# Splitting two more weight chunks into high and low parts, leaving three quarters whole, in a hybrid convolutional decoder step

## The chip, the cores and the metric

The kernel runs on the 8 NeuronCores of one Trainium2 chip, the same program on every core. The metric is the device time of the slowest core in microseconds (us). Times below are of whole runs; a span is the time of one profiled execution from its first to its last instruction on one core.

## What is computed

One layer on 1024 prompt tokens (with 16 meta tokens in front) and 8 sample tokens; `D_MODEL` = 1024. The reference, cut to its core:

```python
z = rmsnorm(h, norm_g)
proj = jnp.einsum('btd,de->bte', z, w_in)
a_val, a_glu, a_gate, b_h, b_c, b_b, b_gate, m_a, m_b = jnp.split(proj, SPLIT_IDX, axis=-1)
u_a = a_val * jax.nn.sigmoid(a_glu)
c_a, new_buf_a = causal_dwconv(buf_a, u_a, conv_a_w)          # width 31
c_a = layernorm(c_a + conv_a_b.astype(c_a.dtype), ln_a_g, ln_a_b)
y_a = jax.nn.silu(c_a) * jax.nn.silu(a_gate)
u_b = b_c * b_h
c_b, new_buf_b = causal_dwconv(buf_b, u_b, conv_b_w)          # width 3
y_b = b_b * c_b * jax.nn.silu(b_gate)
merged = (jax.nn.sigmoid(m_a) * jnp.einsum('btc,cd->btd', y_a, w_pa)
          + jax.nn.sigmoid(m_b) * jnp.einsum('btc,cd->btd', y_b, w_pb))
h = h + jnp.einsum('btd,de->bte', merged, w_out)
```

A final rmsnorm and the new convolution states are outputs too. Everything is float32.

## The kernel before, in words

Each core takes 128 own prompt tokens, the 30 before them, and one sample token; it reads all weights. Channels lie on the 128 partitions, in 8 blocks (`K` = 8), tokens in the free dimension. Each of the twelve 1024x1024 weight matrices is cut in two chunks of 512 columns (2 MB): `CHUNKS` is the order in which they are loaded and used. SP copies them in halves of 1 MB into `ring`, which holds four chunks; the copy into a slot waits until its old half has been used (line 243 behind lines 234 to 242).

PE handles a chunk in one of two ways. *Unsplit* (`tile`, line 757): four tiles of 128 output channels, the weights stationary and 129 to 159 tokens moving, in plain fp32, which the profile shows as two matmul records per block, so 64 a chunk. *Split* (`split_chunk`, line 776; kinds `ma`, `pa`, `out`): tokens stationary, 512 weight columns moving, so that tokens lie on the output's partitions. Weights and tokens are each written as a high part in fp32r and the rest (low): `high_part` on ScalarE (line 344), `low_part` on GpSimd (line 280), a quarter chunk at a time, into `w_high` and `w_low` with room for `PARTS` = 6 quarters; `stationary_high` on ScalarE (line 347) and `stationary_low` on VectorE (line 544) for the tokens. Three matmuls per block (high x high, low x high, high x low), 24 a chunk.

A split chunk holds no column for the sample token. VectorE makes that product itself: `sample_product` (lines 574, 577) multiplies a weight block by the token's value per partition and accumulates 128x512 in PSUM, eight times a chunk; `turn_products` and `add_products` (lines 583, 589) transpose and reduce it, and PE sums over partitions (`sum_sample`, line 800).

The tiles leave PSUM on ScalarE (kinds in `ON_ACT`) or VectorE, four banks in turn. Of branch A, taps of the convolution are multiplied on ScalarE and added on GpSimd, or run on VectorE (line 485); VectorE joins them (`channel_sums`), removes the mean (`mean_off`), sums the squares (`square_sums`) and normalises (`normalise`, lines 622, 624), PE forming the channel means. At the end `mix_a` (tokens on partitions) is turned by PE into `conv_sum` (`turn`, line 810), VectorE adds it to `mix_b` (`merge`, line 550) and the result is split for `out`. Each engine runs its program in order; what is queued behind a waiting instruction waits too.

## Time and profile before

| | |
|---|---|
| runs shown | 191.37 and 192.8 us, median 192.09 |
| the profiled execution | 191.78 us, span of its slowest core (core 0) 189.8 |
| spans of the eight cores | 186.1 to 189.8 us |
| busy on core 0 | PE 178.9 us (94%), weight loads 171.9, VectorE 143.1 (75%), GpSimd 89.8 (47%), ScalarE 84.2 (44%) |
| chain that ended last | PE 80%, DMA 11%, VectorE 2% |
| read from HBM | 52.32 MB, DMA engines busy until about 165 us |

In the profile PE is TensorE's matmuls, PEld its weight loads, DVE VectorE, ACT ScalarE, POOL GpSimd, SP the engine that issues most copies. A row of the timeline begins with the start and the duration in us; what stands in square brackets is idle time of the engine ahead of the row, and what ended it.

### The profile page before, as it was taken

Reading aid. Unit: us, or ns where it says so; the run is one execution under the profiler, and the core shown is the slowest. Engines: PE = TensorE matmul, PEld = TensorE weight load, DVE = VectorE, ACT = ScalarE, POOL = GpSimd, SP = SyncE. Lnnn points to the kernel's source line nnn. Section 1 sums busy time; section 2 is a strip of 40 time slices with the busy share of each in tenths; the row PEclk is TensorE's granted clock in tenths of the full one; section 3 lists DMA queues with packets and bytes.
Section 4 is the critical chain, followed back from the end, with each engine's and each line's share of the span. In section 5 each row is a group of like instructions: output and inputs, shape, how many; then the busy total and the mean of one; then the engine's idle time right before and its main releaser. Section 6 shows DMA issues by size and latency. Waiting matters only on the chain.

```text
span 189.8 us, 3604 instructions; the slowest of 8 cores (186.1 to 189.8 us)
## 1 busy us (share of the span) xinstructions
PE 178.9 (94%) x1354; PEld 171.9 (91%) x1354; DVE 143.1 (75%) x348; ACT 84.2 (44%) x198; POOL 89.8 (47%) x67
## 2 busy tenths in 40 slices
PE   7599999999999999999999999999999999699960
PEld 7599999999999999999999999898898998598850
DVE  0627189588999999996346999799937935999972
ACT  3205004591993694200153885575526504443132
POOL 5000000292365583030200695998945942998930
PEclk9879999999999999999999999999999999999995
DMA  5999999999999999999999999999999999700003
GB/s 144 234 323 295 342 326 324 342 335 323 349 330 332 345 323 328 344 335 311 316 340 344 326 340 314 313 332 302 330 299 332 332 298 338 278 10 0 0 3 111
DMA packets 8513, 53.35 MB, mean 281 GB/s; under 512 B 1072, under 2 KB 1328, under 8 KB 2608
## 3 DMA queue, kind: packets, MB, share of 16 engines
q1 hardware_dynamic: 8208, 52.59, 84.8%
q10 hardware_dynamic: 288, 0.52, 0.7%
q8 instruction: 11, 0.18, 0.4%
q14 instruction: 6, 0.05, 0.1%
HBM read 52.32 MB, written 0.79 MB: 280 GB/s over the span
## 4 chain that ended last, share of the span: by engine, by line
PE 80%; DMA 11%; issue 2%; DVE 2%; ACT 1%; SPq 1%; ACTq 0%; DVEq 0%
PE bank L772 67%; PE bank L789 12%; DMA ring<-w_halves 7%; DMA ring<-w_first 4%; DVE dot_bank L577 1%; SPq L249 0%; ACT z L441 0%; ACT sq L436 0%; PE stat L755 0%; DVE z L539 0%; DVE mix_a L536 0%; SPq L250 0%; PE conv_sum L810 0%; ACT st_z L355 0%; PE stat L800 0%
## 5 line engine op out<-in xcount | busy, mean ns | idle before, releaser
L772 PE MATMUL bank<-z,ring 128*128 128x129 f32 (+2 forms) x960 | 112.9, 279 | 0.0
L772 PEld LDWEIGHTS bank<-z,ring 128*128 128x128 f32 x960 | 112.3, 190 | 0.0
L280 POOL TENSOR_TENSOR w_low<-ring,w_high 128x1024 fp32r<-128x1024 f32 x24 | 59.4, 2506 | 24.9 <-ACT w_high L344 24.9
L485 DVE SCALAR_TENSOR_TENSOR conv_sum<-ua,cst,conv_sum 128x128 f32<-128x128 f32 x160 | 42.8, 348 | 0.0
L291 POOL TENSOR_TENSOR tap_sum<-tap_sum,gate_a 128x512 f32<-128x512 f32 x10 | 12.1, 1208 | 40.3 <-ACT gate_a L373 39.5
L344 ACT ACTIVATE w_high<-ring 128x1024 fp32r<-128x1024 f32 x24 | 24.4, 1050 | 9.6 <-DMA ring<-w_halves 9.6
L772 PE MATMUL bank<-gate_b,ring 128*128 128x129 f32 x128 | 15.2, 275 | 0.0
L772 PEld LDWEIGHTS bank<-gate_b,ring 128*128 128x128 f32 x128 | 14.8, 191 | 0.2
L291 POOL TENSOR_TENSOR tap_sum<-tap_sum,sq 128x512 f32<-128x512 f32 x8 | 10.7, 1342 | 6.1 <-ACT sq L373 5.9
L373 ACT ACTIVATE gate_a<-ua,cst 128x128 f32<-128x128 f32 x40 | 13.1, 392 | 0.3 <-POOL tap_sum L291 0.2
L789 PE MATMUL bank<-w_high,st_z 128*128 128x512 f32 x32 | 13.0, 405 | 0.0
L297 POOL TENSOR_TENSOR gate_b<-conv_b,gate_b 128x129 f32<-128x129 f32 x8 | 3.6, 459 | 19.4 <-ACT gate_b L327 11.5
L789 PE MATMUL bank<-w_low,st_z 128*128 128x512 f32 x32 | 12.6, 395 | 0.0
L789 PE MATMUL bank<-w_high,st_z_low 128*128 128x512 f32 x32 | 12.6, 394 | 0.0
L772 PE MATMUL bank<-xg,ring 128*128 128x159 f32 x64 | 10.6, 330 | 2.0 <-DMA ring<-w_first 2.0
L772 PEld LDWEIGHTS bank<-xg,ring 128*128 128x128 f32 x64 | 10.3, 216 | 2.2 <-DMA ring<-w_first 2.2
L373 ACT ACTIVATE sq<-ua,cst 128x128 f32<-128x128 f32 x32 | 10.6, 392 | 1.0 <-POOL tap_sum L291 0.8
L577 DVE SCALAR_TENSOR_TENSOR dot_bank<-ring,z,dot_bank 128x512 f32<-128x512 f32 x14 | 10.5, 754 | 0.5
L327 ACT ACTIVATE gate_b<-bank 128x129 f32<-128x129 f32 x8 | 2.2, 280 | 18.2 <-PE bank L772 17.7
L524 DVE TENSOR_TENSOR ua<-bank,sig 128x159 f32<-128x159 f32 x8 | 2.6, 324 | 7.8 <-PE bank L772 7.8
L789 PEld LDWEIGHTS bank<-w_low,st_z 128*128 128x128 f32 x32 | 6.0, 188 | 1.5
L789 PEld LDWEIGHTS bank<-w_high,st_z_low 128*128 128x128 f32 x32 | 6.0, 188 | 1.3
(127 smaller groups left out, 191.5 us busy)
## 6 DMA issues: line engine op xcount, KB each, us to landing
ring<-w_halves SPq DMA_DIRECT2D x46, 1024.0 KB, 13.8
ring<-w_first SPq DMA_DIRECT2D x4, 512.0 KB, 9.1
x<-x_t SPq DMA_DIRECT2D x1, 640.0 KB, 5.8
bh<-tail_in SPq DMA_DIRECT2D x1, 512.0 KB, 8.4
ub<-tail_in SPq DMA_DIRECT2D x1, 512.0 KB, 11.5
state_t<-state ACTq DMA_DIRECT2D x1, 256.0 KB, 9.2
y_t<-z ACTq DMA_DIRECT2D x1, 256.0 KB, 2.6
y_t<-z SPq DMA_DIRECT2D x1, 256.0 KB, 2.7
```

The costliest lines, as they stand in the source:

```text
L280: G.tensor_tensor(w_low[:, n % PARTS, :, :], raw(n), w_high[:, n % PARTS, :, :].bitcast(F32), ALU.subtract)\
L291: G.tensor_tensor(tap_sum[:, js, :], tap_sum[:, js, :], tap_prod[i % 2][:, js, :], ALU.add).then_inc(tap_added, 1)
L297: G.tensor_tensor(gate_b[:, j, :], conv_b[:, j, :], gate_b[:, j, :], ALU.mult).then_inc(gated_ready, 1)
L327: A.activation(dst[:, columns(j)] if kind in SPLIT else dst[:, j, :], psum(t), func).then_inc(act_emptied, 1)
L344: A.activation(w_high[:, n % PARTS, :, :], raw(n), ACT.Copy).then_inc(w_high_ready, 1)
L373: A.activation((tap_prod[i % 2] if i else tap_sum)[:, j, :], ua[:, j, i:i + OWN], ACT.Copy, scale=const(j, C_WA + i))\
L485: V.scalar_tensor_tensor(out=out, in0=u, scalar=const(j, C_WA + i), in1=acc, op0=ALU.mult, op1=ALU.add).then_inc(conv_step, 1)
L524: V.tensor_tensor(ua[:, j, :], psum(t), sig[:, j, :], ALU.mult).then_inc(dve_emptied, 1)
L577: V.scalar_tensor_tensor(out=acc, in0=w, scalar=one_token, in1=acc, op0=ALU.mult, op1=ALU.add).then_inc(step, 1)
L772: last = T.matmul(psum(t), plain(c, q)[:, k, :], src[:, k, src.shape[2] - width(t):], start=(k == 0), stop=(k == K - 1))
L789: last = T.matmul(psum(t), rows[:, k, :], w[:, n % PARTS, k % KQ, :], start=(k == 0 and i == 0), stop=(k == K - 1 and i == 2))
```

## The change

`mb 0` (first half of the gate of branch B in the mixture) and `pb 0` (first half of branch B's projection) become split chunks too, so eight of 24 chunks are. They move earlier in `CHUNKS`: `mb 0` behind `bb 0`, `pb 0` behind `bb 1`; `agate`, `ma` and `pa` follow in a new order. Three quarters of `out` (`WHOLE`) are no longer split: PE multiplies `merged` by the raw quarter in fp32, 512 columns at a time, with no high and low parts. The first half of the mixture now joins with tokens on partitions (`mix_b_rows`), so that only its sum is turned; `merged` holds the second half alone. ScalarE makes four of the eight products of `out 1` for the sample token (`last_products`), GpSimd adds them in three steps, VectorE adds the result. The tables of which part and which product follows which tile are written anew.

```diff
-SPLIT = ("ma", "pa", "out")
+SPLITS = [("mb", 0), ("pb", 0), ("ma", 0), ("ma", 1), ("pa", 0), ("pa", 1), ("out", 0), ("out", 1)]
 CHUNKS = [("glu", 0), ("val", 0), ("glu", 1), ("val", 1), ("bh", 0), ("bc", 0), ("bh", 1), ("bc", 1),
-          ("bgate", 0), ("bb", 0), ("bgate", 1), ("bb", 1), ("agate", 0), ("agate", 1), ("ma", 0), ("mb", 0),
-          ("ma", 1), ("mb", 1), ("pa", 0), ("pb", 0), ("pa", 1), ("pb", 1), ("out", 0), ("out", 1)]
+          ("bgate", 0), ("bb", 0), ("mb", 0), ("bgate", 1), ("bb", 1), ("pb", 0), ("agate", 0), ("ma", 0),
+          ("agate", 1), ("ma", 1), ("mb", 1), ("pa", 0), ("pa", 1), ("pb", 1), ("out", 0), ("out", 1)]
+WHOLE = {(("out", 0), 3), (("out", 1), 2), (("out", 1), 3)}
...
+            LOW_AFTER = {1: (0,), 2: (1,), 3: (2, 3)}
             for j in range(K):
                 wait_emptied(pool, AT["bgate", j])
                 G.tensor_tensor(gate_b[:, j, :], conv_b[:, j, :], gate_b[:, j, :], ALU.mult).then_inc(gated_ready, 1)
+                for n in LOW_AFTER.get(j, ()):
+                    low_part(n)
...
+            for n, (dst, src) in enumerate(((0, 1), (2, 3), (0, 2))):
...
+                G.tensor_tensor(last_prod[dst], last_prod[dst], last_prod[src], ALU.add).then_inc(last_added, 1)
...
+                if (kind, j) == ("bb", PER):
+                    act.wait_ge(taps_joined, 1)
+                    wait_emptied(act, AT["bb", PER - 1])
+                    stationary_high(st_yb, yb, 0, yb_high)
+                if (kind, j) == ("bb", K - 1):
+                    wait_emptied(act, AT["bb", K - 1])
+                    stationary_high(st_yb, yb, 1, yb_high)
...
+            def last_products(ks):
+                for k in ks:
...
+                    A.activation(last_prod[k], quarter_of(OUT1, k // KQ)[:, k % KQ, :], ACT.Copy, scale=merged_s[:, k:k + 1])\
+                        .then_inc(last_multiplied, 1)
...
                     V.tensor_tensor(mix_a[:, columns(j)], psum(t), mix_a[:, columns(j)], ALU.mult).then_inc(dve_emptied, 1)
+                    if j == 0:
+                        wait_emptied(dve, t)
+                        V.tensor_tensor(mix_a[:, columns(0)], mix_a[:, columns(0)], mix_b_rows[:, :], ALU.add).then_inc(rows_merged, 1)
...
+            def part_sample_b():
+                js = tiles_of(0)
+                dve.wait_ge(sample_summed, PB0 + 1)
+                dve.wait_ge(mix_s_ready, QUARTERS)
+                for s in range(QUARTERS):
+                    V.tensor_tensor(quarter(part_bs, s, js), sample_quarter(PB0, s), quarter(mix_bs, s, js), ALU.mult)\
+                        .then_inc(part_bs_ready, 1)
...
+                if (kind, j) == ("bb", PER):
                     square_sums()
+                    stationary_low(st_yb_low, st_yb, yb, 0, yb_high, yb_low)
                 if (kind, j) == ("bb", K - 1):
...
+                    stationary_low(st_yb_low, st_yb, yb, 1, yb_high, yb_low)
                     normalise()
...
+                    if (r, k // KQ) in SPLIT_PARTS:
...
+                    else:
+                        if k % KQ == 0:
+                            wait_loaded(pe, c, k // KH)
+                        if kind == "out":
+                            pe.wait_ge(merged_ready, k // 2 - 1)
+                        rows = {"ma": z[:, k, HALO:HALO + OWN], "pa": ya[:, k, 0:OWN], "out": merged[:, k - PER, :]}[kind]
+                        last = T.matmul(psum(t), rows, quarter_of(r, k // KQ)[:, k % KQ, :], start=(k == 0), stop=(k == K - 1))
...
+                if (kind, j) == ("agate", K - 2):
+                    pe.wait_ge(part_bs_ready, QUARTERS)
+                    sum_sample(MA0)
```

Three places in the order of the engines' programs. First, VectorE around the tiles `bb 4` to `bb 7` (each emptied into `gate_b`, which is `yb`); `conv_a` holds branch A, `dot_bank` the sample products. Before:

```order
L613 TENSOR_TENSOR conv_a<-conv_a,stat 128x1032 [waits mean_done]
L530 TENSOR_TENSOR gate_b<-bank0,gate_b 128x129 [waits gated_ready,tile_done]
L530 TENSOR_TENSOR gate_b<-bank1,gate_b 128x129 [waits gated_ready,tile_done]
L618 TENSOR_REDUCE var_sum<-sq 128x129 [waits c_squared]
L530 TENSOR_TENSOR gate_b<-bank2,gate_b 128x129 [waits gated_ready,tile_done]
```

And now, in the same place:

```order
L590 TENSOR_TENSOR gate_b<-bank1,gate_b 128x129 [waits gated_ready,tile_done]
L649 SCALAR_TENSOR_TENSOR dot_bank<-ring,gate_b,dot_bank 128x512 [waits dot_step1,dve_emptied] x2
L711 TENSOR_REDUCE var_sum<-sq 128x129 [waits c_squared]
L610 TENSOR_TENSOR st_yb_low<-gate_b,st_yb 128x512 [waits yb_high]
L590 TENSOR_TENSOR gate_b<-bank2,gate_b 128x129 [waits gated_ready,tile_done]
L649 SCALAR_TENSOR_TENSOR dot_bank<-ring,gate_b,dot_bank 128x512 [waits dot_step1,w_loaded3,dve_emptied]
L590 TENSOR_TENSOR gate_b<-bank3,gate_b 128x129 [waits gated_ready,tile_done]
L649 SCALAR_TENSOR_TENSOR dot_bank<-ring,gate_b,dot_bank 128x512 [waits dot_step1,dve_emptied]
L590 TENSOR_TENSOR gate_b<-bank0,gate_b 128x129 [waits gated_ready,tile_done]
L610 TENSOR_TENSOR st_yb_low<-gate_b,st_yb 128x512 [waits yb_high]
L715 RECIPROCAL rstd<-std 128x129 [waits std_ready]
L717 TENSOR_TENSOR conv_a<-conv_a,rstd 128x1032 [waits rstd_ready]
```

Between the tiles now stand products of `pb 0` and the two subtractions that make `st_yb_low`.

Second, VectorE behind `pb 0`'s and `ma 0`'s products, now; the four rows on 32 partitions are `part_sample_b`, for which PE waits ahead of `agate 6`:

```order
L723 TENSOR_TENSOR conv_a<-conv_a,gate_a 128x516 [waits act_emptied,swished]
L662 STREAM_TRANSPOSE dot_turned<-dot_bank 128x512 [waits dot_ready,dot_step0]
L610 TENSOR_TENSOR st_ya_low<-conv_a,st_ya 128x512 [waits ya_high]
L668 TENSOR_REDUCE dot_part<-dot_turned 128x16 [waits sample_summed,dot_turn]
L676 TENSOR_TENSOR part_bs<-stat,mix_bs 32x4 [waits mix_s_ready,sample_summed]
L676 TENSOR_TENSOR part_bs<-stat,mix_bs 32x4 x3
```

The wait of PE that it feeds, in PE's program (two tiles of `agate`, the sample sum, the next tile):

```order
L853 MATMUL bank0<-z,ring 128x129 [waits act_emptied]
L853 MATMUL bank0<-z,ring 128x129 x7
L886 MATMUL stat<-dot_part,quarters 128x16 [waits dot_ready,part_bs_ready]
L853 MATMUL bank1<-z,ring 128x129 [waits act_emptied,w_loaded1]
L853 MATMUL bank1<-z,ring 128x129 x7
```

Neither `part_bs` nor a sample sum inside `agate` was there before.

Third, VectorE where it empties `pa 1` into `mix_a`, for which the second turning waits. Before:

```order
L574 TENSOR_SCALAR dot_bank<-ring,merged_s 128x512 [waits dot_turn,w_loaded4,merged_s_ready]
L558 TENSOR_TENSOR st_z_low<-merged,st_z 128x256 [waits m_high]
L577 SCALAR_TENSOR_TENSOR dot_bank<-ring,merged_s,dot_bank 128x512 [waits dot_step0,merged_s_ready] x3
L536 TENSOR_TENSOR mix_a<-bank3,mix_a 128x512 [waits act_emptied,tile_done]
L533 TENSOR_TENSOR mix_b<-bank0,mix_b 128x129 [waits act_emptied,tile_done]
```

And now:

```order
L599 TENSOR_TENSOR mix_a<-bank0,mix_a 128x512 [waits act_emptied,tile_done]
L602 TENSOR_TENSOR mix_a<-mix_a,mix_b_rows 128x512 [waits dve_emptied]
L662 STREAM_TRANSPOSE dot_turned<-conv_sum 128x512 [waits dot_ready,dot_step1]
L599 TENSOR_TENSOR mix_a<-bank1,mix_a 128x512 [waits act_emptied,tile_done]
L690 TENSOR_TENSOR part_s<-stat,mix_as 32x4 [waits mix_s_ready,sample_summed]
L690 TENSOR_TENSOR part_s<-stat,mix_as 32x4 x3
L683 TENSOR_TENSOR merged_s<-part_s,part_bs 128x4 [waits part_bs_ready,part_s_ready]
L668 TENSOR_REDUCE dot_part<-dot_turned 128x16 [waits sample_summed,dot_turn]
L646 TENSOR_SCALAR dot_bank<-ring,merged_s 128x512 [waits dot_turn,w_loaded4,merged_s_ready]
```

The products of `out` stood ahead of the emptying of `pa 1`; they now stand behind it.

## Rows read from the trace of the kernel before

**Rows 1.** Spans of the cores: core, us from first to last instruction, granted clock

```profile
core 0: 189.8 us, clock 0.980
core 3: 188.9 us, clock 0.984
```

**Rows 2.** Chain that ended last, in order of time: start us, us, what

```profile
95.23 0.22 PE stat L755 x2
95.45 7.15 PE bank L772 x64
...
117.12 5.61 PE bank L789 x24
122.72 0.13 PE stat L800 x2
...
183.44 0.70 DVE z L539
```

**Rows 3.** Who waited for whom: engine, line, releaser, us in total, times, longest

```profile
PE bank L772 <- DMA ring<-w_first: 2.0, 1, 2.0
...
PE conv_sum L810 <- DVE mix_a L536: 1.9, 1, 1.9
```

**Rows 4.** Stretches: length, busy us (instructions) of each engine, clock, DMA share, GB/s

```profile
8.00:12.00 4.00, 3.68 (x16) 3.68 (x17) 2.48 (x2) 0.00 (x0) 0.00 (x0) 0.57 1.02 318
12.00:16.00 4.00, 4.00 (x31) 4.00 (x31) 0.84 (x1) 1.25 (x2) 0.00 (x0) 1.00 0.95 297
...
164.00:168.00 4.00, 2.12 (x19) 2.04 (x19) 3.66 (x10) 2.60 (x3) 4.00 (x3) 1.00 0.25 104
...
102.80:183.40 80.60, 78.72 (x549) 71.95 (x547) 66.01 (x98) 40.98 (x72) 60.27 (x25) 1.00 0.77 251
```

**Rows 5.** Timeline of VectorE from 99 us: start us, us, engine, line, operation

```profile
99.07 0.29 DVE L530 TENSOR_TENSOR gate_b<-bank,gate_b 128x129 f32<-128x129 f32 x1 [1.49 <-PE bank L772]
99.27 2.02 DVE L618 TENSOR_REDUCE var_sum<-sq 128x129 f32<-128x1032 f32 x1
...
106.09 3.32 DVE L624 TENSOR_TENSOR conv_a<-conv_a,rstd 128x1032 f32<-128x1032 f32 x1
109.33 4.77 DVE L577 SCALAR_TENSOR_TENSOR dot_bank<-ring,z,dot_bank 128x512 f32<-128x512 f32 x6
...
114.89 0.69 DVE L589 TENSOR_REDUCE dot_part<-dot_turned 128x16 f32<-128x512 f32 x1
...
121.40 2.88 DVE L544 TENSOR_TENSOR st_ya_low<-conv_a,st_ya 128x512 fp32r<-128x512 f32 x1
...
125.64 1.41 DVE L544 TENSOR_TENSOR st_ya_low<-conv_a,st_ya 128x512 fp32r<-128x512 f32 x1
...
165.23 0.68 DVE L536 TENSOR_TENSOR mix_a<-bank,mix_a 128x512 f32<-128x512 f32 x1
...
166.03 0.71 DVE L597 TENSOR_TENSOR part_s<-stat,mix_as 32x4 f32<-32x4 f32 x4
```

**Rows 6.** GpSimd's low parts: one in the timeline; all, by line (ns min/median/max)

```profile
105.95 2.37 POOL L280 TENSOR_TENSOR w_low<-ring,w_high 128x1024 fp32r<-128x1024 f32 x1 [9.87 <-ACT w_high L344]
...
L280 POOL TENSOR_TENSOR w_low<-ring,w_high x24: 2356/2398/3352, 106.0 to 177.9; 128x1024 fp32r<-128x1024 f32 x24
```

**Rows 7.** Timeline of ScalarE from 116 us, columns as in rows 5

```profile
116.87 0.63 ACT L347 ACTIVATE st_ya<-conv_a 128x512 fp32r<-128x512 f32 x1 [1.22 <-DVE conv_a L630]
...
124.05 1.28 ACT L327 ACT_TABLE_LOAD   x1
125.35 0.60 ACT L327 ACTIVATE mix_a<-bank 128x512 f32<-128x512 f32 x1
...
162.59 2.00 ACT L344 ACTIVATE w_high<-ring 128x1024 fp32r<-128x1024 f32 x2 [1.16 <-DMA ring<-w_halves]
```

**Rows 8.** DMA issues from 110 to 130 us: count, KB each, median us to landing

```profile
ring<-w_halves SPq DMA_DIRECT2D x6, 1024.0 KB, 9.2
```

**Rows 9.** Costliest groups of the page: busy us, mean ns of one, idle before

```profile
L291 POOL TENSOR_TENSOR tap_sum<-tap_sum,gate_a 128x512 f32<-128x512 f32 x10 | 12.1, 1208 | 40.3 <-ACT gate_a L373 39.5
```

More of the change, by code:

```diff
@@ L63 @@
 PARTS = 6
+SPLIT_PARTS = [(r, q) for r in range(len(SPLITS)) for q in range(4) if (SPLITS[r], q) not in WHOLE]
 ACT_TAPS = 10
@@ L409, in _ @@
+                if (kind, j) in (("pb", K - 2), ("pb", K - 1)):
+                    merged_high(j - PER)
+                if (kind, j) == ("pb", K - 1):
+                    last_products(range(PER))
                 if (kind, j) == ("bh", 0):
@@ L722, in _ @@
[L722 to L730 removed]
+                if (kind, j) == ("pb", PER + 1):
+                    part_sample(1)
+                if (kind, j) in (("pb", K - 3), ("pb", K - 1)):
+                    merge(j // 2)
+                if (kind, j) == ("pb", K - 2):
+                    merged_low(2)
@@ new lines, in _ @@
+                if (kind, j) == ("pb", K - 1):
+                    merged_low(3)
+                for r, k in PRODUCTS_LAST.get((kind, j), ()):
+                    sample_product(r, k)
+            turn_products(OUT0)
+            sample_product(OUT1, 5)
+            add_products(OUT0)
+            empty(AT["out", 0])
+            sample_product(OUT1, 6)
+            sample_product(OUT1, 7)
+            turn_products(OUT1)
+            add_products(OUT1)
+            empty(AT["out", 1])
+            dve.wait_ge(sample_summed, OUT1 + 1)
```

332 lines of the change are left out of this document (174 added, 158 removed).

## The prediction

> **What bounds the kernel now.** I read the spans of the cores first: the slowest is core 0, and core 3 is 0.9 us behind it [rows 1], so what core 0 alone loses is worth no more than 0.9 us until core 3 has lost it too. The profiled execution took 191.78 us for a span of 189.8, so 2.0 us lie around the span; the median of the runs shown is 192.09. The chain of work that ended last, in order of time, is one long run of TensorE: four tiles of an unsplit chunk (64 matmul records) take 7.15 us, a split chunk (24 records, 512 columns wide) 5.61 us, a sample sum 0.13 us, until the last residual addition starts at 183.44 [rows 2]. Both kinds move 2 MB of weights. Then I read what PE waits for: apart from the first weights (2.0 us) only one wait is left, 1.9 us at the second turning of `mix_a` [rows 3]; there VectorE emptied the tile `pa 1` only at 165.23 [rows 5], behind sample products of `out`. Between 102.8 and 183.4 PE is busy 78.7 of 80.6 us, VectorE 66.0, GpSimd 60.3, ScalarE 41.0, at a granted clock of 1.00 [rows 4]. So time is saved by less work on PE, as long as VectorE and GpSimd, which have 14 and 20 us to spare, still hand it its operands.
>
> **PE's work.** Two chunks, `mb 0` and `pb 0`, go from unsplit to split: 2 x (7.15 - 5.61) = 3.08 us less [rows 2]. Three quarters of `out` go the other way: six stationary blocks of three records at 5.61/24 = 234 ns give way to plain fp32, which no row shows 512 wide. An unsplit record of 129 columns takes 7.15 us/64 = 112 ns; scaled by 512/129 it is 443 ns, two of them per block. A quarter is then 4 x 443 = 1.77 us against 1.40. From below: no dearer than a split quarter, 0 more; from above, two passes of a split record, 468 ns, 0.47 more. The scaled value is nearest in kind, so +0.37 per quarter, +1.1 us. Two more sample sums exist (8 for 6); six for five lie ahead of the last tile, +0.13, and the one behind it lies beside the last addition. Net: -1.85 us.
>
> **The wait that goes.** `pa 1` now stands right behind `pa 0`, and VectorE empties it ahead of the first products of `out` (third pair of order rows); the turning needs it only after `pb 4`, 1.8 us later. I take the whole 1.88 us off; with what core 3 allows, 0.9 is the lower end. Floor so far: 191.78 - 1.85 - 1.88 = 188.05 us.
>
> **A new wait at `pb 0`.** PE now needs the low part of `yb` (`st_yb_low`), made by two new subtractions on VectorE. PE's own times follow from the chain: `bb 4` began at 95.45, so `bgate 4` at 88.08 is where `mb 0` now starts; it ends at 93.69, `bgate 4` to `7` with the channel mean at 101.06, one sample sum, `bb 4` is ready at 103.0, `bb 7` and the variance at 108.6, and the fifth block of `pb 0`, which waits for the second subtraction, is due at 111.4. VectorE from 103.0: empty `bb 4` 0.2 (the distance between its row and the next), two products at 0.80 (4.77/6), the sums of squares 2.0, first subtraction x1, then `bb 5`, a product, `bb 6`, a product: 2.0 [rows 5]. It comes to `bb 7` at 108.8 + x1, 0.29 later ScalarE copies the high half in 0.63 [rows 7], and the second subtraction ends at 109.7 + x1 + x2. The wait is x1 + x2 - 1.7. Behind it VectorE has the normalisation and the next products, so PE and VectorE slip together. No row shows x with 512 columns of `yb`; the nearest are the same subtraction of `ya`, 2.88 and 1.41 us, while GpSimd made low parts without pause, and 0.68 for one of equal size with an operand in PSUM [rows 5]. Ends: 2 x 0.68, no wait; 2 x 2.88, 4.1 us. GpSimd starts the four low parts of `pb 0` at about 102 and is done near 112 (2.40 each, [rows 6]), so the first subtraction lies in their midst (mean of the rows, 2.15) and the second at their end (1.41): 1.9 us.
>
> The rows show why these two numbers differ: the normalising product started 0.14 us after a low part of 2.37 us and ended 1.1 us after that part, in all 3.32 [rows 5, 6]. The Trainium skill, page SBUF — State Buffer, section Who interferes with whom, states that a VectorE instruction with two SBUF inputs and a GpSimd instruction that reads SBUF exclude each other for a whole instruction. By that rule, with which these rows agree, x is 0.68 plus what is left of one part, up to 3.05, and the wait is between 0 and 4.4 us: the rule speaks against putting these subtractions here.
>
> **Two smaller new waits.** Ahead of `agate 6` PE waits for `part_bs` and then sums `ma 0`. From the end of `ma 0`: ScalarE's `mix_a` 0.60 and the copy of `ya` 0.63 [rows 7], the subtraction x, the reduction 0.69, four small products 0.71 [rows 5], with hand-overs 2.7 + x, against two tiles of PE, 3.58. With x from 0.68 to 2.88 the wait is 0 to 2.0; 1.41 gives 0.5. Then GpSimd: the eight parts of `pa` start when ScalarE has copied the second half of `ya` and then made the first high part, about 3.4 us after PE starts `ma 1` (VectorE has six products, 4.8 us, and the gating from `part_bs` on, PE two tiles, 3.6 us, up to `ma 1`). 8 x 2.40 = 19.2 ends 22.6 us behind that start, with one exclusion of 0.7 23.3; PE reaches the last quarter of `pa 1` after three split chunks less one quarter, one unsplit one and two sums, 22.8. The wait is 0 to 1.2 (two exclusions); I take 0.3, since one half-met exclusion is likeliest.
>
> **What I cost at nothing.** Five more table loads on ScalarE (1.28 each, [rows 7]) lie in its idle half; the one nearest to PE stands between `mb 0` and `bgate 4`, whose bank PE wants again four tiles later. Without that cover each is up to 1.28. The four last products on ScalarE (like its copies 0.63 each) and the two additions on GpSimd that follow the last of them (1.21 each, [rows 9]) take about 5 us from the last copy of `merged`; VectorE needs as long for the six products and the transpose, reduction and residual addition ahead of its own addition. Uncovered, 1.21 us. The weights: the ring's slots of `pb 0` are freed by its last product, which now stands behind the normalisation, so SP issues one copy about 2 us later than before. Copies landed 9.2 us after issue [rows 8] where 1.05 MB at about 310 GB/s [rows 4] need 3.4, so two stand ahead of it and the stream does not stop. ScalarE still waited for `out`'s weights at 162.59 [rows 7], 9 us ahead of PE's use; a PE that is 1 to 4 us earlier leaves 5. Should the stream end later, every us counts.
>
> **Sum.** 188.05 + 1.9 + 0.5 + 0.3 = 190.75, so 190.7 us, 0.7% under the median.
>
> **Rivals.**
> 1. *No new wait.* VectorE meets GpSimd between two parts. For it: 0.68 needs no luck beyond phase. Against: four parts run without pause. 188.05, up to 189.3 with one of the waits.
> 2. *VectorE becomes the bound.* The stretch loses 3.7 us, VectorE gains there some 7.5 us (two subtractions 4, two more products 1.6, one transpose and reduction 1.4, small ones): 73.5 of 76.9. If half of its 14.6 us of idle time [rows 4] stays because its order makes it wait, its end is where it was: 191.8. It decides if VectorE comes to `bb 7` later than 111.5.
> 3. *The clock falls after the new wait; this one ends slower than before.* After PE's 2.0 us without weights the clock was 0.57 from 8 to 12 us, with 16 records in 4 us for 31 in the next 4, a loss of 1.9 us; after the 1.88 us at 164 it stayed at 1.00 [rows 3, 4]. If a wait of 1.9 us at `pb 0` does what the first did, 190.7 + 1.9 = 192.6. It decides with that wait at 2 us or above. The Trainium skill, page Perfetto Trace Analysis, section Matmul Optimizations, states that the matmul engine scales its power with use and wants matmuls back to back; the trace agrees at 8 us and not at 164.
> 4. *All subtractions meet a whole low part*: 188.05 + 4.1 + 2.0 + 1.2 = 195.3.
>
> **How the numbers follow.** Forecast (one to three us of waits, 189.3 to 191.5) 0.48; rival 1 0.20; rival 2 0.16; rival 3 0.11; rival 4 0.05. The price of the unsplit quarters moves all by -1.1 to +0.3, the wait that goes by +1.0. The range 188.2 to 192.8 leaves out about half of rival 1's lower part, rival 4 and a part of rival 3. A measurement of this kernel can tell about 2%: faster means under 188.25, slower over 195.93. Faster 0.10 (rival 1 with cheap quarters), slower 0.04, within 2% 0.86.
>
> **What would show it.** The chain should have split chunks of 5.61 us in place of two of 7.15, unsplit quarters of about 1.77, and the wait for `mix_a` at the second turning gone. The waits list should have PE waiting for `st_yb_low` for about 1.9 us near 111, and for `part_bs` near 133; VectorE's two `st_yb_low` rows should sum to about 3.6 us. The forecast is wrong if PE waits for nothing there (then near 188), if the granted clock drops behind the wait, or if PE waits for weights.

## The result and the profile after

| | before | changed |
|---|---|---|
| median of the runs | 192.22 us | 194.39 us |
| ratio, with 95% interval | 1 | 1.011 [1.008, 1.014] |
| the profiled execution | 191.78 us | 192.89 us, the quickest of its runs |
| span of the slowest core | 189.8 us (core 0) | 191.1 us (core 2) |

The changed kernel is 1.1% slower, within 2% and yet clear of no change; I had forecast 190.7 us, 0.7% faster. One run of the changed kernel, at 216 us, was disturbed and is left out of the ratio; so are such runs below, five of the seven of `e4_products_first` among them. Line numbers in this part are the changed kernel's (in the experiments up to eight more, in `e8_vector_products` up to 15 fewer). Cores, as in [rows 1]:

```profile
core 0: 188.3 us, clock 0.997
core 1: 190.0 us, clock 0.989
core 2: 191.1 us, clock 0.987
```

One stretch tells where the time went. It runs from the start of `bgate 4` (before) or `mb 0` (after), the first place at which the two programs differ on TensorE, to the end of `out`. First core 0 before, then core 2 after; columns as in [rows 4]:

```profile
88.00:183.40 95.40, 93.52 (x681) 86.75 (x680) 73.55 (x106) 44.45 (x78) 62.12 (x29) 1.00 0.80 263
```

```profile
88.10:184.90 96.80, 92.81 (x600) 80.84 (x598) 85.73 (x123) 54.26 (x90) 72.36 (x35) 1.00 0.78 258
```

TensorE works 0.7 us less and stands still 4.0 us instead of 1.9: together the 1.4 us by which the stretch is longer. VectorE gained 12 us of busy time here; time in which a step is held up counts as busy. The waits of TensorE on core 2 after, columns as in [rows 3]:

```profile
PE stat L886 <- DVE dot_part L668: 2.6, 2, 2.0
...
PE bank L871 <- issue: 1.1, 1, 1.1
...
PE bank L871 <- DVE st_yb_low L610: 0.2, 1, 0.2
```

The first row holds two waits for a sample sum's reduction: 0.60 ahead of `agate 3` (the sum of `pb 0`) and 2.02 ahead of the second turning (the sum of `pa 1`). The other two are the wait at `pb 0`: 1.15 at its first block, where VectorE's first subtraction ended at 110.14 and TensorE went on at 110.24 (the row names no releaser), and 0.23 at its fifth, behind the second subtraction. These are 4.0 us. The old wait of [rows 3] is gone by name and stands 0.6 us further on under another.

The chain that ended last on core 2 of the changed kernel begins with what held that sum (start, us, what):

```profile
163.76 0.06 DVE merged_s L683
...
163.96 1.78 issue
165.74 0.68 DVE dot_part L668
166.42 0.14 issue
166.55 0.37 PE stat L886 x2
...
176.96 1.72 PE bank L879 x4
```

and the timeline of VectorE on that core shows the late steps themselves, with the low parts of GpSimd that ran beside two of them behind it:

```profile
107.27 2.87 DVE L610 TENSOR_TENSOR st_yb_low<-gate_b,st_yb 128x512 fp32r<-128x512 f32 x1
...
112.76 0.69 DVE L610 TENSOR_TENSOR st_yb_low<-gate_b,st_yb 128x512 fp32r<-128x512 f32 x1 [0.70 <-ACT st_yb L384]
...
115.44 3.46 DVE L717 TENSOR_TENSOR conv_a<-conv_a,rstd 128x1032 f32<-128x1032 f32 x1
...
159.32 1.60 DVE L602 TENSOR_TENSOR mix_a<-mix_a,mix_b_rows 128x512 f32<-128x512 f32 x1
...
163.76 2.05 DVE L683 TENSOR_TENSOR merged_s<-part_s,part_bs 128x4 f32<-128x4 f32 x1
165.74 0.67 DVE L668 TENSOR_REDUCE dot_part<-dot_turned 128x16 f32<-128x512 f32 x1
```

```profile
107.24 2.35 POOL L307 TENSOR_TENSOR w_low<-ring,w_high 128x1024 fp32r<-128x1024 f32 x1
```

```profile
163.42 2.37 POOL L307 TENSOR_TENSOR w_low<-ring,w_high 128x1024 fp32r<-128x1024 f32 x1
```

`merged_s` at line 683 adds four columns. It starts at 163.76, inside a low part that ends at 165.79, and ends at 165.81. On core 0, where it started 0.3 us before a part's end, it took 0.34:

```profile
162.67 0.34 DVE L683 TENSOR_TENSOR merged_s<-part_s,part_bs 128x4 f32<-128x4 f32 x1
```

On six cores the wait behind it was 1.72 to 2.02 us, on cores 0 and 5 it was 0.31 and 0.49. The rule cited ahead of the result (the Trainium skill, page SBUF — State Buffer, section Who interferes with whom) says that the one that comes second is blocked for the other's whole instruction. The trace agrees: the addition of four columns ended 0.02 us after the part, and the first subtraction at `pb 0`, with 512 columns, 0.55 after the part that had started 0.03 us before it (110.14 and 109.59).

Core 1 lost something more. Behind its 1.72 us wait the granted clock fell to the lower of its two levels, 1.2 GHz, with 19 matmul records in 3.4 us where the same time holds 30 afterwards (below). On cores 2 and 6 it had been low from 8 to 12 us (0.57 and 0.58), behind the first weights, as on core 0 before [rows 4]. That lies ahead of the stretch compared here, and it is part of why these two are the slowest.

```profile
165.20:168.60 3.40, 3.40 (x19) 3.40 (x18) 3.10 (x10) 0.00 (x0) 2.50 (x2) 0.51 0.02 5
168.60:172.00 3.40, 3.40 (x30) 3.32 (x30) 2.46 (x8) 1.37 (x2) 1.46 (x1) 0.99 0.00 0
```

### The profile page after: what moved, and what is told of

Same layout as the page of the kernel before. It is cut to its first block and busy times, and to the rows that moved or that the text cites. A ratio compares the mean times of both kernels' runs of the same rounds, so it can differ in the third digit from the quotient of the medians.

```text
span 191.1 us, 3507 instructions; the slowest of 8 cores (188.3 to 191.1 us)
## 1 busy us (share of the span) xinstructions
PE 178.6 (93%) x1272; PEld 166.4 (87%) x1272; DVE 156.5 (82%) x366; ACT 98.9 (52%) x215; POOL 104.7 (55%) x75
## 5 line engine op out<-in xcount | busy, mean ns | idle before, releaser
L853 PE MATMUL bank<-z,ring 128*128 128x129 f32 (+2 forms) x896 | 106.6, 280 | 0.0
L853 PEld LDWEIGHTS bank<-z,ring 128*128 128x128 f32 x896 | 105.9, 190 | 0.3
L307 POOL TENSOR_TENSOR w_low<-ring,w_high 128x1024 fp32r<-128x1024 f32 x29 | 70.7, 2467 | 12.0 <-ACT w_high L381 12.0
L381 ACT ACTIVATE w_high<-ring 128x1024 fp32r<-128x1024 f32 x29 | 29.7, 1049 | 6.5 <-DMA ring<-w_halves 5.6
L649 DVE SCALAR_TENSOR_TENSOR dot_bank<-ring,z,dot_bank 128x512 f32<-128x512 f32 x21 | 15.8, 754 | 0.8
L871 PE MATMUL bank<-w_high,st_z 128*128 128x512 f32 x34 | 14.2, 419 | 0.0
L871 PE MATMUL bank<-w_low,st_z 128*128 128x512 f32 x34 | 13.4, 395 | 0.0
L871 PE MATMUL bank<-w_high,st_z_low 128*128 128x512 f32 x34 | 13.4, 395 | 0.0
L364 ACT ACTIVATE sig<-bank 128x159 f32<-128x159 f32 x4 | 1.2, 304 | 13.2 <-PE bank L853 13.2
L871 PEld LDWEIGHTS bank<-w_high,st_z 128*128 128x128 f32 x34 | 6.4, 188 | 1.8 <-POOL w_low L307 0.3
```

The lines of the kernel that those rows point to most:

```text
L307: G.tensor_tensor(w_low[:, n % PARTS, :, :], raw(n), w_high[:, n % PARTS, :, :].bitcast(F32), ALU.subtract)\
L364: A.activation(dst[:, :], psum(t), func).then_inc(act_emptied, 1)
L381: A.activation(w_high[:, n % PARTS, :, :], raw(n), ACT.Copy).then_inc(w_high_ready, 1)
L649: V.scalar_tensor_tensor(out=acc, in0=w, scalar=one_token, in1=acc, op0=ALU.mult, op1=ALU.add).then_inc(step, 1)
L853: last = T.matmul(psum(t), plain(c, q)[:, k, :], src[:, k, src.shape[2] - width(t):], start=(k == 0), stop=(k == K - 1))
L871: last = T.matmul(psum(t), rows[:, k, :], w[:, n % PARTS, k % KQ, :], start=(k == 0 and i == 0), stop=(k == K - 1 and i == 2))
```

## The experiments

Each kernel was timed in five rounds beside the kernel before; the ratio is to that kernel, and the changed kernel's is 1.011. Theory A: the loss is VectorE steps with two operands in SBUF that GpSimd's low parts hold up. B: VectorE is too full, so a wait taken away turns up at the next place. C: the clock.

### Three ways to free the sum of `pa 1`

**GpSimd out of the way.**

```diff
             for n in range(4, len(SPLIT_PARTS)):
+                if n == 25:
+                    pool.wait_ge(merged_s_ready, 1)
                 low_part(n)
```

> The changed kernel with one line more, on GpSimd: it waits for merge_sample before the second low part of out, so that no part can begin ahead of that instruction. VectorE's order and its operands in SBUF stay as in the changed kernel. Theory A (merge_sample is held by the part that runs beside it): it takes 0.15 to 0.2 us on every core instead of up to 2.05, TensorE waits 0.2 us ahead of the sum of pa 1 instead of 1.7 to 2.0 on six cores, and the time falls as it did with the operand in PSUM and with the other order, to 1.004 to 1.008 of the kernel before. The parts come up to 2 us later, which nothing waits for, since TensorE uses them 8 us later. Rival (the gain of those two runs came from their changed order and memory places, not from GpSimd's absence): the wait stays at 1.7 to 2.0 us, or moves to a late low part in the output projection; 1.010 to 1.013.

192.15 us, 1.0015 [0.999, 1.004]. `merge_sample` took 0.16 us on all eight cores; TensorE waited 0.16 or 0.17 ahead of the sum, on core 5 0.37 (and 1.06 at the first turning; that follows below). VectorE and GpSimd of core 2:

```profile
165.10 0.16 DVE L685 TENSOR_TENSOR merged_s<-part_s,part_bs 128x4 f32<-128x4 f32 x1
```

```profile
165.35 7.00 POOL L307 TENSOR_TENSOR w_low<-ring,w_high 128x1024 fp32r<-128x1024 f32 x3 [0.82 <-DVE merged_s L685]
```

A wait of 0.82 us added on GpSimd, with nothing moved on VectorE, gives back 0.9 of the 1.1%. That is more than I expected, though the interval overlaps those of the next two. Of the three it is the only one whose interval lies clear of the changed kernel's, [1.008, 1.014].

**One operand in PSUM.**

```diff
-mix_as, mix_bs, part_s, part_bs, merged_s = ... sb("part_bs", K), ...
+mix_as, mix_bs, part_s, merged_s = ...
+part_bs = stat_bank[:, 448:448 + PER]
```

> The changed kernel with the sample row's four columns part_bs kept in PSUM instead of SBUF; order and amounts of work are the same, but merge_sample now has one operand in SBUF and one in PSUM. Theory A (the instruction was held because both its operands are in SBUF and GpSimd was in a low part): merge_sample takes 0.15 to 0.3 us on every core instead of up to 2.05, and the wait of TensorE ahead of the sum of pa 1 falls from 1.7 to 2.0 us to about 0.2 to 0.5; time about 193.0. Rival (the 2.05 us are a wait for a semaphore or for the results of the four multiplications ahead of it, and would be there wherever the operand lies): the row stays at 2 us and the wait at 1.7 to 2.0 us; time 194.4.

192.58 us, 1.0057 [1.002, 1.010]. `merge_sample` again 0.16 on every core, the wait 0.16. On core 3 the next step of the same kind stood out, the addition of `mix_b_rows`; VectorE, then the three parts of GpSimd that it met, then the clock behind it:

```profile
157.92 6.26 DVE L603 TENSOR_TENSOR mix_a<-mix_a,mix_b_rows 128x512 f32<-128x512 f32 x1
```

```profile
156.58 2.41 POOL L308 TENSOR_TENSOR w_low<-ring,w_high 128x1024 fp32r<-128x1024 f32 x1
```

```profile
158.94 2.39 POOL L308 TENSOR_TENSOR w_low<-ring,w_high 128x1024 fp32r<-128x1024 f32 x1
```

```profile
161.29 2.34 POOL L308 TENSOR_TENSOR w_low<-ring,w_high 128x1024 fp32r<-128x1024 f32 x1
```

```profile
163.80:167.20 3.40, 2.96 (x14) 2.97 (x15) 3.22 (x10) 1.75 (x4) 0.35 (x1) 0.51 0.35 101
```

It came while one part ran, missed two hand-overs, and ran after the third part, which ended at 163.63. TensorE waited 3.1 us at the first turning, and its clock fell. This profiled run took 194.41 us, the others in the ratio 191.98 to 192.84.

**The other order.**

```diff
                     part_sample(0)
-                    merge_sample()
                     add_products(PA1)
+                    merge_sample()
```

> The changed kernel with one pair of VectorE steps in the other order: the reduction that TensorE's sample sum of pa 1 waits for stands ahead of merge_sample, not behind it. Theory A (the 128x4 addition of merge_sample, two operands in SBUF, is held for 2.05 us on core 2 by a GpSimd low part, and the reduction stands behind it): the wait of TensorE ahead of that sum, 1.7 to 2.0 us on cores 1, 2, 3, 4, 6 and 7 of the changed kernel's profile, falls under 0.4 us on every core; the 128x4 addition still takes up to 2 us, behind the reduction; the time falls by 1 to 2 us, from 194.4 to about 192.8. Theory B (VectorE at 82% has no room left, so a wait that is taken away turns up at the next place): the wait goes but TensorE waits as long in the output projection for merged_low; time 194.4. Theory C (what makes the changed kernel slow is the granted clock, which fell to half for 3.4 us on core 1 after its wait here): the gain is more than the wait, 2 to 3.5 us, since the fall goes too: about 191.5.

192.64 us, 1.0068 [1.002, 1.012]: theory A's time, though by the interval alone not told from the changed kernel's. The wait is gone on all cores; `merge_sample` is still held, 1.2 to 1.7 us on seven cores, but behind the reduction. B has a share: what stands behind it comes late too, and on these seven TensorE now waits 0.4 to 0.8 us in `out` (core 2, below). On the eighth, core 5, the addition of `mix_b_rows` took 6.28 us and TensorE waited 3.3 ahead of the first turning; this profiled run took 195.24 us, 2.6 over the median.

```profile
PE bank L879 <- DVE st_z_low L626: 0.8, 1, 0.8
```

**Both steps with an operand in PSUM.** As with `part_bs` in PSUM, and the product of `pa 0` goes back into its bank:

```diff
                     if j == 0:
-                        wait_emptied(dve, t)
-                        V.tensor_tensor(mix_a[:, columns(0)], mix_a[:, columns(0)], mix_b_rows[:, :], ALU.add).then_inc(rows_merged, 1)
+                        V.tensor_tensor(psum(t), psum(t), mix_a[:, columns(0)], ALU.mult).then_inc(rows_merged, 1)
+                        dve.wait_ge(rows_merged, 1)
+                        V.tensor_tensor(mix_a[:, columns(0)], psum(t), mix_b_rows[:, :], ALU.add).then_inc(dve_emptied, 1)
...
```

> As the run with part_bs in PSUM, and the addition of mix_b_rows to pa's first half takes its product from PSUM too: the product is written back into its bank and added from there, so neither of the two new VectorE steps ahead of the turnings has two operands in SBUF. On one core of the last run the addition had taken 6.26 us (1.60 on others) while ten GpSimd low parts ran without a pause, and TensorE then waited 3.1 us ahead of the first turning and its clock fell to half. Theory A (the hold is by operands in SBUF; where GpSimd's parts follow each other without a pause it can last several parts): the addition takes 0.6 to 0.75 us on every core, no core waits over 0.3 us ahead of either turning, no core's clock falls behind them; the time falls by 0.3 to 1 us against that run's 192.6, to about 192.0, and scatters less. Rival (the 6.26 us were a chance disturbance of that core, not this mechanism): with the operands in PSUM some core still shows such a step, and the time stays at 192.6.

192.61 us, 1.0039 [1.001, 1.007]. The addition takes 0.69 us on all eight cores:

```profile
161.18 0.69 DVE L603 TENSOR_TENSOR mix_a<-bank,mix_b_rows 128x512 f32<-128x512 f32 x1
```

Before, it had taken 1.60, and on one core each 3.97 (core 5 of the first experiment), 6.26 and 6.28: steps of 2.3 to 2.4 us, one low part each. No core waited over 0.2 us ahead of either turning, and no core's clock fell behind them. That the time fell further against one operand in PSUM can't be told: the intervals overlap.

### The waits at `pb 0` and at `agate 3`

**The sums of the squares into VectorE's pause.**

```diff
+                if (kind, j) == ("bgate", K - 1):
+                    square_sums()
                 if (kind, j) == ("bb", PER):
-                    square_sums()
                     stationary_low(st_yb_low, st_yb, yb, 0, yb_high, yb_low)
```

> The changed kernel with the 2.1 us reduction of the squares (square_sums) moved ahead of the emptying of bb 4, into 2.8 us in which VectorE had nothing to do. Theory A (the first half of st_yb_low took 2.87 us where the second, free of GpSimd, took 0.69; it came late by less than the 2.1 us that stand ahead of it): the wait of TensorE at the first b-projection chunk, 1.15 us on all cores, goes to under 0.2; at most 0.3 us is seen at its second half; the subtraction keeps its 2.9 us or not by chance; time falls by 1.0 to 1.5 us, to about 193.1. Theory B (VectorE has no room left): the 1.15 us turn up again at agate 3 (0.6 us there now) and at the sum of pa 1; time 194.4.

193.36 us, 1.0095 [1.006, 1.013]: a miss. The wait at the start of `pb 0` and that at `agate 3` went, but 1.14 us came at the fifth block: now the second subtraction met a part. VectorE and GpSimd of core 5:

```profile
110.01 2.52 DVE L610 TENSOR_TENSOR st_yb_low<-gate_b,st_yb 128x512 fp32r<-128x512 f32 x1 [0.70 <-ACT st_yb L384]
```

```profile
109.61 2.38 POOL L307 TENSOR_TENSOR w_low<-ring,w_high 128x1024 fp32r<-128x1024 f32 x1
```

The part ended at 111.99, and 0.54 us later the subtraction did. Seven cores then waited 1.72 to 1.74 us for the sum of `pa 1`, the eighth 3.3 at the first turning (an addition of 6.27 us once more), and on five of the eight the clock fell. So the waits moved on, as B said, but to steps that the hold had lengthened; that a lack of time is not the reason is shown only further on, in the freed kernel. The time can't be told from the changed kernel's.

**The last products of `pb 0` ahead of the normalisation.**

```diff
-                              ("bgate", 7): ((PB0, 0), (PB0, 1)), ("bb", 4): ((PB0, 2), (PB0, 3)), ("bb", 5): ((PB0, 4),), ("bb", 6): ((PB0, 5),),
+                              ("bgate", 7): ((PB0, 0), (PB0, 1)), ("bb", 4): ((PB0, 2), (PB0, 3)), ("bb", 5): ((PB0, 4),), ("bb", 6): ((PB0, 5),), ("bb", 7): ((PB0, 6),),
...
-            PRODUCTS_LAST = {("bb", 7): ((PB0, 6), (PB0, 7)), ("pa", 1): ((OUT0, 0), (OUT0, 1), (OUT0, 2), (OUT0, 3)),
+            PRODUCTS_LAST = {("pa", 1): ((OUT0, 0), (OUT0, 1), (OUT0, 2), (OUT0, 3)),
...
                     stationary_low(st_yb_low, st_yb, yb, 1, yb_high, yb_low)
+                    sample_product(PB0, 7)
                     normalise()
```

> The changed kernel with the last two products of the first b-projection chunk's sample row moved ahead of the 3.5 us normalisation, into the two pauses of 0.7 and 1.0 us that VectorE has around the second subtraction. Theory A: the wait of TensorE at agate 3 (0.60 us on all cores) goes to under 0.1; the ring's slot comes free about 6 us sooner, and the hole in the weight stream between 121.6 and 127.7 us shrinks to under 2 us, so that later weights land up to 4 us sooner; time falls by 0.5 to 1 us, to about 193.6. Rival (the late weights are what later parts wait for, so that the end moves by more than the wait): 1.5 to 3 us, to about 192. Theory B (VectorE has no room): the 0.6 us turn up later; time 194.4.

1.0152 [1.010, 1.021], from two runs, 194.29 and 194.96 us. I had expected 193.6: a miss. That it is slower than without the edit is not shown, as the intervals overlap. The 0.60 us at `agate 3` went on all cores. But all eight now waited 1.72 to 1.77 us for the sum of `pa 1`, the two that had met a part's end among them, and on six the clock fell (the expectation of `e11_products_first` says five); core 4 (waits, then the stretch behind it):

```profile
PE stat L887 <- DVE dot_part L668: 1.7, 1, 1.7
```

```profile
164.60:168.00 3.40, 3.40 (x19) 3.40 (x18) 3.10 (x10) 0.00 (x0) 2.46 (x2) 0.52 0.03 5
```

**All of it freed.** Both PSUM operands, the early squares, and:

```diff
-                              ("bgate", 7): ((PB0, 0), (PB0, 1)), ("bb", 4): ((PB0, 2), (PB0, 3)), ("bb", 5): ((PB0, 4),),
+                              ("bgate", 7): ((PB0, 0), (PB0, 1)), ("bb", 5): ((PB0, 4),),
...
-            PRODUCTS_LAST = {("bb", 7): ((PB0, 6), (PB0, 7)),
+            PRODUCTS_LAST = {("bb", 4): ((PB0, 2), (PB0, 3)), ("bb", 7): ((PB0, 6), (PB0, 7)),
...
+                if n == 7:
+                    pool.wait_ge(yb_low, 2)
                 low_part(n)
```

> As e5_both_psum, and at the first b-projection chunk: the reduction of the squares stands in VectorE's pause ahead of bb 4, the first subtraction of st_yb_low stands ahead of two sample products, not behind, and GpSimd waits for the second subtraction before its fourth weight part of that chunk, so that no part runs while that subtraction does. Theory A (both subtractions were held by GpSimd: 2.87 us against 0.69 free of it; in the run with the early squares the second took 2.52 us and TensorE waited 1.14 us for it): the second takes about 0.7 us, TensorE waits under 0.3 us in the chunk (1.15 and 0.23 in the changed kernel), and under 0.2 us at agate 3 (0.6); time 1.5 to 2 us under e5_both_psum, about 190.3, below the kernel before (192.0 to 192.2). Rival (GpSimd has no slack: with the wait its fourth part comes too late for TensorE): a wait of 0.5 to 1.5 us for a low weight part in the same chunk, and time 191.5 to 192. Theory B (VectorE has no room): the waits turn up later, time 192.0.

189.59 us, 0.9903 [0.987, 0.994]: theory A, and faster than both kernels. The subtractions took 1.36 and 0.73 us. On core 5, its slowest, one wait of 0.2 us is left between the first weights and the end of `out`:

```profile
PE bank L859 <- DMA ring<-w_first: 2.2, 1, 2.2
...
PE stat L892 <- DVE dot_part L673: 0.2, 1, 0.2
```

**The same without GpSimd's wait.**

```diff
             for n in range(4, len(SPLIT_PARTS)):
-                if n == 7:
-                    pool.wait_ge(yb_low, 2)
                 low_part(n)
```

> As e6_freed, without GpSimd's wait for the second subtraction of st_yb_low: one line less, everything else the same. Theory A (that subtraction is held by a GpSimd low part that begins while it could run, and TensorE waits for it in the middle of the first b-projection chunk): the subtraction takes about 2.5 us again instead of 0.73, TensorE waits 1.0 to 1.2 us before the chunk's fifth step where e6_freed has none, and the time rises by 1.2 us, from 0.990 to 0.996 of the kernel before (about 190.9). Rival (the gain of e6_freed came from the new order on VectorE alone; a wait on a busy engine can only cost): no such wait, the time is that of e6_freed or less, 0.987 to 0.990.

189.12 us, 0.9869 [0.983, 0.991]: the rival's result. No wait for a subtraction came back; the second took 0.72 to 0.74 us on all cores. On core 5 it began 0.17 us before a part's end:

```profile
110.84 0.72 DVE L613 TENSOR_TENSOR st_yb_low<-gate_b,st_yb 128x512 fp32r<-128x512 f32 x1 [0.70 <-ACT st_yb L385]
```

```profile
108.64 2.37 POOL L308 TENSOR_TENSOR w_low<-ring,w_high 128x1024 fp32r<-128x1024 f32 x1
```

The parts stand where they stood in `e3_squares_early`: the third ends 6.1 us behind the start of `bb 4`'s emptying, on core 5 of both. What moved is the subtraction, from 6.5 us behind that start to 5.95, since the first one, ahead of the two products, met less of a part and took 1.36 us in place of 2.17. So the second now comes just ahead of the hand-over and not 0.4 us behind it. The hold is still there; its phase is good. GpSimd's line isn't needed.

**The last products, on the freed kernel.** The edit that had brought no gain, made on top of `e6_freed`; the tables change in the same way:

```diff
                     stationary_low(st_yb_low, st_yb, yb, 1, yb_high, yb_low)
+                    sample_product(PB0, 7)
                     normalise()
```

> As e6_freed, with the last two products of the first b-projection chunk's sample row moved ahead of the normalisation, into VectorE's two pauses. Done alone on the changed kernel this closed the wait at agate 3 but the wait at pa 1's sum was then 1.72 us on all cores and the clock fell on five, and the time rose by 0.4%. Theory A (that rise came through the hold of merge_sample, whose place against GpSimd's parts had moved): with merge_sample's operand in PSUM no wait and no fall of the clock appears, and the time is that of e6_freed within 0.3 us, 0.988 to 0.992. Rival (the earlier weights themselves do harm, by ScalarE's and GpSimd's parts coming sooner and colliding with other steps): some wait of 0.5 us or more appears between 115 and 180 us and the time rises by 0.5 to 1 us, to 0.993 or more.

189.63 us, 0.9895 [0.985, 0.994]: theory A, with no wait over 0.17 us between `mb 0` and the end of `out`. The wait of 1.7 us that all cores had with this edit alone is not there where `merge_sample` has an operand in PSUM.

### The clock, ScalarE's products, the unsplit quarters

**Filling TensorE's wait.**

```diff
+                    wait_emptied(pe, t - BANKS)
+                    for _ in range(7):
+                        T.matmul(bank[t % BANKS][:, 0:P], ones[:, :], ones[:, :], start=True, stop=True)
                     pe.wait_ge(part_s_ready, QUARTERS)
                     sum_sample(PA1)
```

> The changed kernel with seven 128x128 multiplications of ones, some 0.22 us each, put into TensorE's wait ahead of the sample sum of pa 1; their result is overwritten. TensorE does 1.5 us more work in the place of 1.7 to 2.0 us of waiting on most cores. Theory C (part of the loss is the granted clock, which falls to half for 3.4 us after this wait on one core in eight of the profile, on five of eight where the wait is 1.73 us on all): no core shows the clock at half after this place, and the time falls by 0.7 to 1.7 us from 194.4, to about 193.2. Rival (the clock does not depend on the wait, or the loss is the wait alone): clock falls stay, or the time stays at 194.4 or rises to 195, since on the cores whose wait was 0.3 to 0.5 us the filling costs about 1.1 us.

193.54 us, 1.0101 [1.007, 1.013]. In the profiled run no core's clock fell behind this place, where it had on one core of the changed kernel and on five and six of eight in two experiments; so far C. But the time can't be told from the changed kernel's. So the falls go with the wait; that they are a small part of the median is likely and not shown, as the two intervals leave room for some tenths of a per cent.

**The four products back on VectorE.** GpSimd's additions and VectorE's one go too.

```diff
-                    last_products(range(PER))
...
-                first = PER if r == OUT1 else 0
+                first = 0
...
-                             ("pb", 7): ((OUT0, 6), (OUT1, 4), (OUT0, 7))}
+                             ("pb", 7): ((OUT0, 6), (OUT1, 0), (OUT0, 7), (OUT1, 1), (OUT1, 2), (OUT1, 3), (OUT1, 4))}
```

> The changed kernel with the four sample products of the last output chunk back on VectorE (0.74 us each, behind merged_low), without ScalarE's products and GpSimd's three additions. My prediction put that part of the change at nothing. If it holds, the time stays at 194.4 within 0.4: the 3 us of products lie ahead of the emptying of out 0, and the end waits for out 1 on TensorE, which ends 1.3 us behind VectorE's last reduction. Rival (VectorE at 82% is the bound of the tail, so ScalarE's products were worth something): the emptying of out 0 and the last reduction come 2 to 3 us later and the end 1 to 2 us, so 195.4 to 196.4.

195.89 us, 1.0222 [1.019, 1.026]: the rival. TensorE is through with `out` before VectorE can empty it: on core 0 it ended at 181.42, and VectorE came to it at 183.14, 1.7 us later. On core 4, the slowest of this profile, it was 0.55 us, behind two falls of the clock.

```profile
183.14 0.68 DVE L597 TENSOR_TENSOR z<-bank,bh 128x512 f32<-128x512 f32 x1
```

**No unsplit quarter.** On top of `e6_freed`:

```diff
-WHOLE = {(("out", 0), 3), (("out", 1), 2), (("out", 1), 3)}
+WHOLE = set()
...
-                          ("pb", 4): (24, 25), ("pb", 5): (26,), ("pb", 6): (27,), ("pb", 7): (28,)}
+                          ("pb", 4): (24, 25), ("pb", 5): (26,), ("pb", 6): (27,), ("pb", 7): (28, 29)}
...
+            high_part(30)
+            high_part(31)
             wait_emptied(act, AT["out", 0])
```

> As e6_freed, with the three unsplit quarters of the output projection split again, so 32 split weight parts in place of 29. My prediction's term: three times 1.77 less 1.40, so 1.1 us less on TensorE. If the term is right and the parts come in time, the time falls by 0.7 to 1.1 us to about 0.985 of the kernel before. Rival (ScalarE and GpSimd cannot make the last three parts in time: GpSimd's part 28 ends at 171.7 us, each part takes 2.4, and ScalarE turns to the sample's products at 171.3): TensorE waits for low parts in the last chunk, up to 3 us, and GpSimd's additions behind them make the sample's tail late; the time rises by 1 to 3 us, to 0.995 to 1.005.

194.01 us, 1.0109 [1.006, 1.015]: the rival, 2% over `e6_freed`. TensorE is not what loses it: `out` took 12.8 us from the start of its first row to the end of its last, with 0.8 of waiting for low parts in it, against 12.4 in `e6_freed`, so that without the waits 0.4 would be saved. The sample's tail is late (core 3): ScalarE's last two high parts and GpSimd's last two low parts push the additions of the products back, and VectorE waits for them:

```profile
183.86 0.70 DVE L663 TENSOR_TENSOR conv_sum<-conv_sum,conv_a 128x512 f32<-128x512 f32 x1 [5.45 <-POOL conv_a L339]
```

## Why the prediction was wrong

**The step that failed: the wait that goes.** "I take the whole 1.88 us off." `pa 1` was emptied early, as I said. But the turning stands behind the sum of `pa 1`, and that behind a reduction which stands behind `merge_sample`, a step that the change adds and that I put among "small ones". It has two operands in SBUF, and GpSimd makes parts there without pause; I had the rule and used it for the subtractions alone, where the arrays are large. The size of the instruction doesn't matter: for 0.16 us of work TensorE waited 1.72 to 2.02 us on six cores. Two experiments take away the meeting and a third moves it behind what TensorE waits for; they bring 1.011 to 1.0015, 1.0057 and 1.0068.

The wait that I took off was of the same kind, and I had not seen it. I put VectorE's lateness down to the sample products of `out`; between them stands a subtraction with two operands in SBUF, which on core 0 took 2.42 us beside a low part, and 0.42 three us earlier, free of one:

```profile
157.54 0.42 DVE L558 TENSOR_TENSOR st_z_low<-merged,st_z 128x256 fp32r<-128x256 f32 x1
...
160.51 2.42 DVE L558 TENSOR_TENSOR st_z_low<-merged,st_z 128x256 fp32r<-128x256 f32 x1 [0.58 <-ACT st_z L355]
```

```profile
160.25 14.41 POOL L280 TENSOR_TENSOR w_low<-ring,w_high 128x1024 fp32r<-128x1024 f32 x6 [6.46 <-ACT w_high L344]
```

All eight cores show it (2.1 to 2.4 us), but TensorE's wait for it was 1.88 us on core 0 alone, 0.59 to 1.16 on cores 1, 3, 5 and 6, and none on the other three. So most cores had less to save than the term says.

**Term by term**, in the stretch of the two window rows:

| term | predicted | measured, core 2 |
|---|---|---|
| TensorE's work | -1.85 | -0.71 |
| the old wait | -1.88 | -1.88, and +2.02 two steps on |
| wait at `pb 0` | +1.9 | +1.38 |
| wait for `part_bs` ahead of `agate 6` | +0.5 | 0.1, in TensorE's work |
| GpSimd late for `pa` | +0.3 | 0 |
| wait at `agate 3` | not named | +0.60 |
| sum | -1.0 | +1.4 |

*TensorE's work* was mis-sized by 1.1 us. `mb 0` took 5.84 us and `pb 0` 5.92 without its waits, not 5.61, so -2.5 instead of -3.1; `out` took 12.2 us in the chain, not 11.4 (a sum of 0.13 in it), so +0.9 for my +1.1 (a quarter 1.72 in the chain, predicted 1.77); `e10_all_split`, without its waits, gives only 0.4 for the three quarters. The rest, about 0.9, I put down to hand-overs at waits, sums and changes of kind, which I had not counted; they were not measured one by one.

*The wait at `pb 0`* was there, through the hold, but not in the place that I had priced: I priced the fifth block, behind the second subtraction, and 1.15 of the 1.38 us stood at the first block, behind the first. By my own times that one is ready at 106.8 + x1, for a chunk due at 108.6; x1 = 2.87 gives 1.07. By x1 + x2 - 1.7 the rows 2.87 and 0.69 give 1.9 in all, for 1.38 measured. I had the first at 2.15 and the second at 1.41, so the sum was luckier than its parts. The *`agate 3`* wait is the same mechanism once more, by the traces: the normalisation took 3.46 us (1.62 in `e6_freed`, where the wait is gone), and two products and a reduction stood behind it.

*At nothing*: the four products on ScalarE cost nothing, and without them the kernel would be 1.1% slower still. "The stream does not stop" was wrong: copies landed at 121.6 and then at 127.7 us; no wait of TensorE for weights came of it.

**The rivals.** Rival 1's time is 0.979 to 0.985 of the kernel before (188.05 and 189.3 over 192.09); with the meetings gone the kernel comes to 0.987 to 0.990, with intervals from 0.983 to 0.994, so near rival 1's upper end. The PSUM operands and the new order on VectorE that free it are not in the change: the saving can be had, and the change as it stands gave it back in new waits. Rival 2 was on by its own condition: VectorE came to `bb 7` at 111.78, past 111.5. But the reason was the holds and not too much work, since nearly the same work fits into 0.987; its time, 191.8, was passed by 1.1 us. Rival 3's time, 192.6, is nearest to the profiled 192.89, and that is luck: its condition, a wait of 2 us at `pb 0`, was not met, and behind that wait of 1.38 the clock stayed at 1.00 on all cores. It fell on one core, at a wait that I had taken off. Rival 4's 195.3 is nearest to the median, 194.39, by luck as well: of the two subtractions at `pb 0` one met a whole low part (2.87), the other none (0.69), and its waits for `part_bs` and for GpSimd came to 0.1 us and to nothing.

**What stays open.** The profiled execution was the quickest of the changed kernel; its median lies 1.5 us above it, that of the kernel before 0.4. Two things on record bear on that. With two operands in SBUF the `mix_b_rows` addition took 3.97 to 6.28 us on one core in four of the eight profiled executions, and in the changed kernel's own on none (1.58 to 1.63). And of the eleven executions in its ratio, the slowest core's mean clock was 0.969 to 0.979 in six, under every core of the profiled one (0.987 or more); in three it was 0.997 or 0.998, and yet that core's span was 191.8 to 192.2 us, where the five cores of the profiled one whose clock had not fallen ahead of the end needed 188.3 to 189.4. So falls of the clock take part in some executions, and in others something that costs 2.4 us or more without one, about the length of a low part. That this is the longer hold is not shown, as none of these executions was profiled.

## What to carry to other kernels

List every VectorE step with two operands in SBUF that an edit adds, however small, look up whether GpSimd works without pause at that time, and price it at the rest of GpSimd's instruction or more; then see what stands behind it in VectorE's order. An operand left in PSUM, another order or a short wait on GpSimd each took TensorE's wait away here: 0.4 to 0.9% for one step of four columns (only the 0.9 clear of noise by itself), 2.0 to 2.4% for all. Read a wait that is to go on every core, and look at what made its releaser late. A wait taken off the path is taken off only when every step ahead of the same point has been priced, not just the one that ended last.

## What was not expected of the hardware

- A held VectorE step can miss the hand-over between two low parts: the addition took 0.69 us with an operand in PSUM, and without it 1.60, 3.97 (one core) or 6.26 to 6.28 (one core each in three profiles), one, two or three parts. So the rest of one part, by which I had priced a hold, is no upper end.
- The granted clock fell behind waits of 1.72 to 1.77 us on some cores and not on others (with the products of `pb 0` moved, on six of eight), and on core 2 of the changed kernel a wait of 2.02 left it at 1.00; the 1.88 us before the change had done nothing either [rows 3, 4].
